# A hybrid encoder on one Trainium2 core: off-diagonal mLSTM decay blocks exponentiated from the rows, and 128 output-gate columns computed with the values

### What is the reference?

```python
proj = h @ w_in                     # q, k, v, output gate, gates, ... of all heads
b = jnp.cumsum(fb, axis=-1)         # running sum of log forget gates
D = b[..., :, None] - b[..., None, :] + ib[..., None, :]
D = jnp.where(causal, D, -jnp.inf)
m_row = jnp.maximum(inter, jnp.max(D, axis=-1))
s = jnp.einsum('bhid,bhjd->bhij', qb, kb) * jnp.exp(D - m_row[..., None])
h = num / jnp.maximum(jnp.abs(den), jnp.exp(-m_row))[..., None]
ml_out = head_rms_norm(ml_h, ml_norm_g, ML_HEADS) * jax.nn.sigmoid(ml_o)

q_dec = qb * jnp.exp(Bc)            # GLA
A = jnp.einsum('bhid,bhjd->bhij', q_dec, kb * jnp.exp(-Bc))
k_tail = kb * jnp.exp(Btot[:, :, None, :] - Bc)
```

### What does the change do?

**Columns.** The value units now hold 512 columns: the 384 values and the first 128 of the output gate, from two DMAs each. The output-gate units hold the other 256. ScalarE takes the 128 columns with a tanh of its own behind each copy of the values.

**Decay blocks.** For heads 1 to 5 the two blocks off the diagonal are no longer made on VectorE with a minimum. ScalarE computes them straight from the row, with the key's column as the bias of the activation (two of 128 columns), and then the remaining 512 columns as before. VectorE makes four blocks of 128. The places in `E` are ordered anew so that the 512 columns are adjacent. Head 0 keeps the old form.

**GLA products.** `decayed()` moves from behind the head sums to behind the shares of neighbourhood heads 2 and 3, in both layers.

```diff
@@ layer_units
-    tm("v", "w_in", C_V, ML)
+    tm_of("v", "w_in", "ab", (C_V, ML), (C_O, P))
...
-    tm("o", "w_in", C_O, ML)
+    tm("o", "w_in", C_O + P, ML - P)
...
-WIDTH = {"v": ML, "nv": NA, "gv": GV, "o": ML, "gg": GV}
+WIDTH = {"v": ML + P, "nv": NA, "gv": GV, "o": ML - P, "gg": GV}
@@ ScalarE
-                        drain(A(eo[:, int(nm[-1]), :], b[:, 0:ML], ACT.Tanh, scale=0.5))
+                        drain(A(eo[:, int(nm[-1]), P:ML], b[:, 0:ML - P], ACT.Tanh, scale=0.5))
...
-                    drain(A(mv[:, t, :, 0:DH], bank(f"v{t}")[:, 0:ML].rearrange("p (h d) -> p h d", d=DH), ACT.Copy))
+                    A(mv[:, t, :, 0:DH], bank(f"v{t}")[:, 0:ML].rearrange("p (h d) -> p h d", d=DH), ACT.Copy)
+                    drain(A(eo[:, t, 0:P], bank(f"v{t}")[:, ML:ML + P], ACT.Tanh, scale=0.5))
...
-                        A(E[:, hh % 2, :], E[:, hh % 2, :], ACT.Exp).then_inc(e_ready, 1)
+                        e = E[:, hh % 2, :]
+                        if hh:
+                            row = decay_row(hh)
+                            A(e[:, 640:768], row[:, 0, P:T], ACT.Exp, bias=gt[:, 0, 0, hh:hh + 1])
+                            A(e[:, 0:128], row[:, 1, 0:P], ACT.Exp, bias=gt[:, 1, 0, 32 + hh:33 + hh])
+                            A(e[:, 128:640], e[:, 128:640], ACT.Exp).then_inc(e_ready, 1)
+                        else:
+                            A(e, e, ACT.Exp).then_inc(e_ready, 1)
@@ VectorE
-                    stt(e[:, 0:256], nb[:, 0, :], aj(0, 0), mlm[:, 0, :], ALU.add, ALU.min)
                     stt(e[:, 256:384], nb[:, 0, P:T], aj(1, 0), mlm[:, 0, 0:P], ALU.add, ALU.min)
                     stt(e[:, 384:512], nb[:, 1, 0:P], aj(0, 1), mlm[:, 1, P:T], ALU.add, ALU.min)
-                    last = stt(e[:, 512:768], nb[:, 1, :], aj(1, 1), mlm[:, 1, :], ALU.add, ALU.min)
+                    if hh:
+                        stt(e[:, 512:640], nb[:, 0, 0:P], aj(0, 0), mlm[:, 0, 0:P], ALU.add, ALU.min)
+                        last = stt(e[:, 128:256], nb[:, 1, P:T], aj(1, 1), mlm[:, 1, P:T], ALU.add, ALU.min)
+                    else:
...
                 heads_sum(0, MLH - 1)
-                decayed()
                 split_lo("ggb")
...
                     if hh == 2:
                         for g in NA_PAIRS[1]:
                             shares_of(g)
+                        decayed()
                         if l:
                             half_lo("xk3", 1)
                         tails()
```

More of the change, by code:

```diff
@@ L60, in tm, with tm_of @@
     def tm(name, m, c, n, halves="ab"):
+        tm_of(name, m, halves, (c, n))
+    def tm_of(name, m, halves, *columns):
         for half in halves:
-            u.append(((l, name + half), m, 4 * "ab".index(half), 4, ((c, n),)))
+            u.append(((l, name + half), m, 4 * "ab".index(half), 4, columns))
     fm("gq", "w_few", (0, P))
@@ L940, in _ @@
                 fm_blocks("qk2", "n1", [(0, 4, KT), (1, 4, KT)])
-                tm_unit("v", ("v0", "v1"), ML, "n1")
+                tm_unit("v", ("v0", "v1"), WIDTH["v"], "n1")
                 free("gt")
@@ L1805, in aj @@
                         return gt[:, t, 0, 32 * d + hh:32 * d + hh + 1]
-                    stt(e[:, 0:256], nb[:, 0, :], aj(0, 0), mlm[:, 0, :], ALU.add, ALU.min)
                     stt(e[:, 256:384], nb[:, 0, P:T], aj(1, 0), mlm[:, 0, 0:P], ALU.add, ALU.min)
                     stt(e[:, 384:512], nb[:, 1, 0:P], aj(0, 1), mlm[:, 1, P:T], ALU.add, ALU.min)
-                    last = stt(e[:, 512:768], nb[:, 1, :], aj(1, 1), mlm[:, 1, :], ALU.add, ALU.min)
+                    if hh:
+                        stt(e[:, 512:640], nb[:, 0, 0:P], aj(0, 0), mlm[:, 0, 0:P], ALU.add, ALU.min)
+                        last = stt(e[:, 128:256], nb[:, 1, P:T], aj(1, 1), mlm[:, 1, P:T], ALU.add, ALU.min)
+                    else:
+                        stt(e[:, 512:768], nb[:, 0, :], aj(0, 0), mlm[:, 0, :], ALU.add, ALU.min)
+                        last = stt(e[:, 0:256], nb[:, 1, :], aj(1, 1), mlm[:, 1, :], ALU.add, ALU.min)
                     if hh:
@@ L1822, in _ @@
                     sc = DH ** -0.5 / 4
-                    stt(w[:, 0:256], s[:, 0, :], sc, e[:, 0:256], ALU.mult, ALU.mult)
+                    stt(w[:, 0:256], s[:, 0, :], sc, e[:, 512:768], ALU.mult, ALU.mult)
                     stt(w[:, 256:384], s[:, 1, P:T], sc, e[:, 256:384], ALU.mult, ALU.mult)
                     stt(w[:, 384:512], s[:, 0, 0:P], sc, e[:, 384:512], ALU.mult, ALU.mult)
-                    drain(stt(w[:, 512:768], s[:, 1, :], sc, e[:, 512:768], ALU.mult, ALU.mult))
+                    drain(stt(w[:, 512:768], s[:, 1, :], sc, e[:, 0:256], ALU.mult, ALU.mult))
                     split_lo(ahead[hh])
```

### What does the profiler show before the change?

How to read it: one execution, slowest core, us unless ns; L and a number is a source line. 1 busy time by engine, 2 the same in 40 slices (tenths; PEclk the granted TensorE clock), 3 DMA queues, 4 the chain that set the end, 5 groups by cost and what they waited for, 6 DMA issues and landing times.

```text
span 840.8 us, 15177 instructions
## 1 busy us (share of the span) xinstructions
PE 830.2 (99%) x6413; PEld 773.4 (92%) x6413; DVE 612.3 (73%) x850; ACT 493.7 (59%) x693; POOL 19.4 (2%) x39
## 2 busy tenths in 40 slices
PE   8999999999999999999999999999999999999997
PEld 7999998889899999999999999888998999999996
DVE  5898977779667566556577988887776776667665
ACT  7955765577665454444568647745765654454534
POOL 5000001000000000000000000010000000000000
PEclk9999999999999999999999999999999999999999
DMA  9777654544437555565446555436516455565551
GB/s 327 239 136 224 228 183 152 200 138 164 150 104 248 200 201 182 178 205 187 151 146 237 151 172 184 179 130 233 175 68 201 149 200 201 186 215 169 182 175 51
DMA packets 112973, 151.40 MB, mean 180 GB/s; under 512 B 3785, under 2 KB 92809, under 8 KB 112905
## 3 DMA queue, kind: packets, MB, share of 16 engines
q1 hardware_dynamic: 112760, 150.16, 53.5%
q10 hardware_dynamic: 144, 0.26, 0.1%
HBM read 147.92 MB, written 1.18 MB: 177 GB/s over the span
## 4 chain that ended last, share of the span: by engine, by line
PE 96%; DVE 1%; ACT 1%; DMA 1%; issue 0%; SPq 0%; ACTq 0%
PE bank L755 26%; PE bank L756 25%; PE bank L757 25%; PE bank L837 5%; PE bank L880 3%; PE bank L964 2%; PE bank L1166 1%; PE bank L1144 1%; PE bank L902 1%; PE bank L977 1%; DMA raw<-in_w_few 1%; PE bank L821 1%; PE bank L1151 0%; PE bank L1099 0%; PE bank L1114 0%; PE bank L1012 0%
## 5 line engine op out<-in xcount | busy, mean ns | idle before, releaser
L1647 DVE TENSOR_TENSOR wlo<-raw,whi 128x2048 fp32r<-128x2048 f32 (+3 forms) x140 | 298.6, 2138 | 96.2 <-ACT whi L1256 95.2
L1256 ACT ACTIVATE whi<-raw 128x2048 fp32r<-128x2048 f32 (+3 forms) x144 | 257.2, 1789 | 49.9 <-PE bank L757 39.2
L755 PE MATMUL bank<-yhi,whi 128*128 128x256 f32 x688 | 190.6, 277 | 0.0
L756 PE MATMUL bank<-ylo,whi 128*128 128x256 f32 x688 | 190.3, 277 | 0.0
L757 PE MATMUL bank<-yhi,wlo 128*128 128x256 f32 x688 | 190.3, 277 | 0.0
L756 PEld LDWEIGHTS bank<-ylo,whi 128*128 128x128 f32 x688 | 129.4, 188 | 0.8
L755 PEld LDWEIGHTS bank<-yhi,whi 128*128 128x128 f32 x688 | 129.2, 188 | 0.9
L757 PEld LDWEIGHTS bank<-yhi,wlo 128*128 128x128 f32 x688 | 129.2, 188 | 0.0
L755 PE MATMUL bank<-whi,xhi 128*128 128x512 f32 (+2 forms) x256 | 90.2, 352 | 0.3 <-issue 0.3
L757 PE MATMUL bank<-whi,xlo 128*128 128x512 f32 (+2 forms) x256 | 88.5, 346 | 0.0
L756 PE MATMUL bank<-wlo,xhi 128*128 128x512 f32 (+2 forms) x256 | 88.4, 346 | 0.0
(11 more groups left out here) (317 smaller groups left out, 1389.1 us busy)
## 6 DMA issues: line engine op xcount, KB each, us to landing
raw<-in_w_up SPq DMA_DIRECT2D x44, 1024.0 KB, 5.0
raw<-in_w_down SPq DMA_DIRECT2D x22, 1024.0 KB, 4.8
raw<-in_w_in SPq DMA_DIRECT2D x10, 1024.0 KB, 5.0
raw<-in_w_xk SPq DMA_DIRECT2D x8, 1024.0 KB, 5.4
raw<-in_w_xv SPq DMA_DIRECT2D x8, 1024.0 KB, 4.9
raw<-in_w_out SPq DMA_DIRECT2D x8, 1024.0 KB, 5.0
raw<-in_w_xq SPq DMA_DIRECT2D x8, 1024.0 KB, 5.2
raw<-in_w_xo SPq DMA_DIRECT2D x8, 1024.0 KB, 4.9
```

The costliest lines, as they stand in the source:

```text
L755: mm(o, s_hi, m_hi, start=first, stop=False, skip_group_check=True)
L756: mm(o, s_hi, m_lo, start=False, stop=False, skip_group_check=True)
L1256: A(weight(whi, gu), raw[:, gu % RING, 0:SIZE[gu]], ACT.Copy).then_inc(hi_done, 1)
L1647: tt(weight(wlo, gu), raw[:, gu % RING, 0:SIZE[gu]], weight(whi, gu), ALU.subtract).then_inc(lo_done, 1)
```

### How fast was the old version?

| | us |
|---|---|
| median of three runs | 843.84 (843.3 to 844.0) |
| profiled execution | 842.58 |
| its span, first to last instruction | 840.8 |
| TensorE busy | 830.2 (99%) |
| VectorE busy | 612.3 (73%) |
| ScalarE busy | 493.7 (59%) |
| GpSimd busy | 19.4 (2%) |

### What was predicted before the run?

TensorE, busy 830.2 of 840.8 us, was taken as the bound. Columns 0, short stops -0.6 and moved block +2.53 gave +1.9 us: 842.58 to 844.5 profiled, plus 1.26 for the median, 845.7 us, range 844.1 to 847.2.

### Did it help?

About level: a run takes 0.35% more time than it did.

The changed kernel is slower. Its median was 846.82 us (six runs, 845.38 to 848.71) against 843.57 for the kernel before on the same chip (six runs, 843.07 to 844.29), a ratio of 1.0035 with an interval of 1.0023 to 1.0048. The profiled execution took 845.38 us with a span of 843.6, which is 2.8 us more than the one before. The forecast was 845.7 with a range of 844.1 to 847.2, so the time lies in the range, above the likeliest case's own 845.1 to 846.3. Executions of one and the same kernel differ by up to 3.3 us.

A forecast was written before the change was run, and what follows sets the result against it.

The forecast's parts named there:

- likeliest case: Whole kernel: short stops go and layer 1 stalls; 845.7 us, own range 845.1 to 846.3, chance 0.66.
- The moved block: GLA products behind shares of neighbourhood heads 2 and 3: cost 0 in layer 0, +2.53 us in layer 1 at xk3.
- Rival 2: Layer 1, shares of heads 2 and 3: VectorE at least 2.4 us earlier hides the moved block; 843.2 us, chance 0.10.
- Removing them gains 0: Behind the head sums: taking the four products (2.53 us) away gains 0, as TensorE has no visible stop behind them.
- 0 for the columns: Value and output-gate matmuls on TensorE: values grow 2.75 us, output gate shrinks 2.8, net 0 within 0.1 us.
- The columns: Value and output-gate stretches per layer: 11.2 and 5.6 us forecast, at 0.233 and 0.116 us a matmul, net 0.
- The short stops: TensorE at mLSTM head 2: stops of 0.19 and 0.14 us both go, -0.3 us per layer, -0.6 in all.
- head start of 0.6 us: Before the mLSTM heads: VectorE shifts about 2.15 us against TensorE's 2.75, so it gains 0.6 us on TensorE.
- The split exponential: mLSTM heads 1 to 5: ScalarE +0.35 us, VectorE saves 0.26, net +0.1 us each; VectorE idle about 1.25 us before products.
- Rival 3: Layer 1, behind the 2.4 us stall: clock falls to 1.2 GHz, adding up to 5.3 us; 848.4 to 851.0 us, chance 0.05.
- Rival 1: Head 2: narrow activations cost over 0.5 us a head, short stops stay, only the stall counts; 846.4 us, chance 0.17.

The follow-up runs named there:

- old place: Changed kernel with the four GLA products of layer 1 back behind the head sums, layer 0 still moved: 844.92 us, ratio 1.0008.
- two stops: Changed kernel with, in layer 1, two of the four products ahead of the second half of xk3 and two behind it: 845.54 us, ratio 1.0025.
- two places: Changed kernel with, in layer 1, two products behind the head sums and two ahead of the first half of xk3: 843.75 us, ratio 1.0003.
- the block behind the split: Changed kernel with the second half of the xk3 split ahead of the four products in layer 1: 847.16 us, ratio 1.0033.

### Why the prediction came out as it did

**The moved block, right.** The stop is where the prediction put it, in mid-block near 537 us on the second half of xk3. The block delays VectorE by the 2.53 us worked out from the earlier trace rows, and TensorE by 2.35, as VectorE came to it 0.17 us earlier; in the move alone, where it came no earlier, TensorE lost 2.53 over the stop. In layer 0 there is no wait. The argument that the delay is VectorE's whole chain and not one instruction was tested by exchanging the two: the wait went to the transposes, at 2.4 us. Rival 2 fell with it, since VectorE came to the shares 0.17 us earlier and not 2.4.

**Two zeros that hold only together.** "Removing them gains 0" holds for the kernel before, in whose trace nothing waits behind the products. It fails once the columns are moved. Then leaving them there costs 1.5 us in layer 0 and 1.3 in layer 1 (the columns alone), or 1.5 in layer 1 (all three edits, products in the old place). The two edits were priced each against the kernel before, and their costs don't add: 1.6 us for the columns alone, 3.0 for the move alone and 0.7 for the exponential alone are 5.3 us over their kernels before, while all three together cost 2.8 to 3.25. The move pays back what the columns cost. So "0 for the columns" was right for the change as a whole and would have been wrong by 2.8 us of TensorE's starts without the move. The prediction followed VectorE only up to the heads, where it is early, and not to the end of the loop, where it is 2 us late; that the two errors cancel was luck.

**The columns, right on TensorE.** 11.00 and 5.84 us were measured, 11.2 and 5.6 forecast. That is 0.229 us a matmul of 512 columns (11.00 / 48), where the forecast took 0.233, and 0.122 one of 256 (5.84 / 48), where it took 0.116. The matmuls of the output gate start 0.120 us apart, as those of xk0 do. The two misses are of 0.2 us each and cancel, so the net is 0.

**The short stops, mis-sized: -0.6 forecast, -0.39 measured.** TensorE's timeline of the changed kernel at head 2, layer 0 and layer 1:

```profile
67.22 0.28 PE L760 MATMUL bank<-xhi,wlo 128*128 128x256 f32 x1
67.44 1.55 PE L967 MATMUL bank<-mv,arena 128*128 128x65 f32 x12
68.83 0.41 PE L758 MATMUL bank<-whi,xhi 128*128 128x320 f32 x1
...
491.15 0.28 PE L760 MATMUL bank<-xhi,wlo 128*128 128x256 f32 x1
491.27 1.45 PE L967 MATMUL bank<-mv,arena 128*128 128x65 f32 x12
492.56 0.41 PE L758 MATMUL bank<-whi,xhi 128*128 128x320 f32 x1
```

In layer 1 the steps are 0.12 and 1.29 us: both stops gone, 0.30 gained. In layer 0 they are 0.22 and 1.39: against 0.31 and 1.40 only 0.10 is gained. These steps repeat in all seven traces with the three edits: 0.21 to 0.23 and about 1.40 in layer 0, 0.12 and about 1.30 in layer 1. The kernel before is less steady in layer 0. Its second trace has 0.15 for the 0.31, and the move alone, which is the same up to there, 0.92, so the gain of 0.10 is that of one pair of traces.

The term that was mis-sized is VectorE's lead. The head start of 0.6 us was right. TensorE's product of head 0's row, VectorE's copy of the gates, and the first steps of head 0:

```profile
47.99 0.50 PE L956 MATMUL bank<-gsplit,unit_row 128*128 128x256 f32 x2
...
48.10 0.42 DVE L1775 COPY gt<-bank 128x256 f32<-128x256 f32 x1 [0.65 <-PE bank L950]
48.64 0.35 DVE L1818 SCALAR_TENSOR_TENSOR arena<-bank,gt,mlm 128x128 f32<-128x128 f32 x1
49.10 0.35 DVE L1819 SCALAR_TENSOR_TENSOR arena<-bank,gt,mlm 128x128 f32<-128x128 f32 x1
```

The copy starts 1.67 us later than at 46.43 while TensorE's last filler before head 2 starts 2.27 us later (67.22 against 64.95): 0.60 us of lead. But from the copy to head 1's first step VectorE takes 56.95 - 48.10 = 8.85 us, where it took 54.99 - 46.43 = 8.56. These 0.29 us were in no term. 0.09 of them are a second wait for TensorE. Head 0 reads its row from PSUM, and TensorE writes it just behind the transposes, to 48.49; the first step starts 0.15 us behind that end, in both layers and in the columns alone as well, and so 0.54 us behind the copy instead of 0.45. The other 0.20 stand in layer 0 alone. There the second step starts 1.00 us behind the copy, with head 0's old order (the columns alone) as with the new one. The new order has a narrow step less behind it by then, which makes the delay 0.20 instead of 0.07. Where nothing waits, the order costs nothing: in the exponential alone head 1 starts 8.57 us behind the copy, as before. What holds the second step back in layer 0 isn't shown.

**The split exponential, right.** VectorE's idle time before the product was forecast as 1.25 us. ScalarE's timeline at head 1 of the changed kernel:

```profile
58.13 0.40 ACT L1408 ACTIVATE arena<-arena,gt 128x128 f32<-128x128 f32 x1 [1.76 <-DVE arena L1822]
58.44 0.39 ACT L1409 ACTIVATE arena<-arena,gt 128x128 f32<-128x128 f32 x1
58.73 0.62 ACT L1410 ACTIVATE arena<-arena 128x512 f32<-128x512 f32 x1
```

and the product on VectorE:

```profile
59.38 0.42 DVE L1838 SCALAR_TENSOR_TENSOR arena<-bank,arena 128x256 f32<-128x256 f32 x1 [1.29 <-ACT arena L1410]
```

The narrow activations start 0.31 and 0.29 us apart, forecast 0.29, and VectorE waits 1.29 us. From VectorE's first step to its product a head takes 2.43 us (56.95 to 59.38) where it took 2.32: +0.11, forecast +0.1. So 0.60 - 0.29 - 0.22 leave 0.09 us of lead at head 2 of layer 0, which is what TensorE gained there by its starts (0.09). The budget of the Trainium skill, "ScalarE: Activation LUTs", "Rules for kernel authors", makes the wait, as an estimate, 0.91 + 0.6 = 1.5 us; the trace shows 1.29, and the measurement decides.

**The clock, underrated.** Rival 3 had a chance of 0.05 and a price of 2.7 to 5.3 us. In the traces of three kernels a fall to about 0.5 goes with the stop of 2.2, 2.4 or 5.0 us, and cost about 0.9, 1.9 and 1.2 us there. Neither profiled execution of the changed kernel has it. But of its twelve executions seven have a mean clock of 0.997 or less, with a median of 846.83 us, and five have 0.998 or more, with 845.74; every execution of the kernel before and of the kernels without one long stop (two stops, two places, columns or exponential alone, old place) is at 0.998 or more. The two groups of the changed kernel overlap (845.35 to 848.71 and 845.05 to 846.97), so its own runs don't prove the price; those of the move alone and of the block behind the split, which separate cleanly, bear it out. That the fall came behind this stop in the seven is argued from the other kernels' traces, since a run without a profile doesn't show where its clock fell. So it is an event of about every second execution that costs 1 to 2 us, and the median carries a part of it. The Trainium skill, "TensorE: Matmul & The Clock Gate", Part 1, says that an idle array is clocked down to 1.2 GHz and comes back only with sustained work, and these traces agree (0.50 to 0.61 in the windows of the fall, then 1.00 again). The prediction cited it and then weighed it by the missing example in the trace. And that example was thinner than it looked: the 1.9 us that it took as the longest stop stand ahead of TensorE's first matmul, and the longest one in the flow of work was 1.6. A stop longer than all that the trace had shown deserved more than 0.05.

**The sum.** Profiled execution to profiled execution: forecast +1.9, measured +2.8. The 0.9 between them are 0.2 for the short stops, -0.2 for the moved block, 0.4 for xk0 and xk1, and 0.5 in the rest, small pieces that no term held. Medians lie 3.25 and 2.8 us apart in the two comparisons, with a lowered mean clock in four of the six executions of the first and three of the second. The mechanism of the forecast's main term was right. That the median still fell into the range owes something to its width, as the terms that were missing nearly all added. Rival 1's time, 846.4, came nearer than the forecast's, by a mechanism that only half applied.

### What carries over to other kernels?

Where TensorE is busy 99% of the time, read first which VectorE results it needs within the next few microseconds, and put movable work where the whole chain has slack: 2.5 us of products cost 0 in one layer and 2.3 to 2.5 in the other, from the same source line, and 0.9 or less in that layer when cut in two and put into two gaps. Price edits in combination: shifting TensorE columns from late to early cost TensorE nothing, took away the room that VectorE's products stood in, and so changed the price of moving them. And if a stop can't be avoided, cut it in two: behind stops of 0.9 and 1.4 us the mean clock stayed up in all nine executions, and with one stop of 2.1 to 2.4 us it was 0.997 or less in 15 of 24.

### What was unexpected of the hardware?

Behind stops of TensorE of 2.2 us (the move alone) and 2.4 us (the block behind the split) the granted clock fell to between 0.50 and 0.61 and stayed low for three to seven microseconds; behind a stop of 1.4 us (two stops) and one of 1.8 us (two places, near 8 us of the span) it didn't, and behind the changed kernel's 2.1 us not in the two traces taken.

The same 48 matmuls of 256 columns took 5.54 and 5.55 us in two traces of the kernel before and 5.74 in two of the changed kernel, at a granted clock of 1.00 without any wait. DMA was busier in the slow ones (1.05 and 1.06 against 0.89, for xk0), but for xk1 0.91 and 0.92 stand against 0.90 and 0.87 with the same 0.20 us. The slowing was there in every kernel that had all three edits in layer 0, and not in those with the columns alone or the exponential alone. Nor is it a property of the program alone: in four of the seven traces with the three edits, the second one of the changed kernel among them, the same 124 matmuls of 256 columns take 14.6 us from about 252 to 266 us, and in the other three, as in both of the kernel before, 14.1. What makes it stays open.
